# An encoder layer on eight cores: rows of x requested after tile 0 has landed, norm factors spread from one row, slope tables built later

## The chip, the cores and the metric

The kernel runs on the 8 cores of one Trainium2 chip, the same program on each. The metric is device microseconds of the slowest core, as the median of several executions. Each core has TensorE (matrix products), VectorE, ScalarE and GpSimd (elementwise work), SyncE (it issues DMAs here and waits for them), and 16 DMA engines that all its transfers share. Granted clock is the share of TensorE's full speed (2.4 GHz) that the chip allows it.

## What is computed

One layer of a bidirectional encoder, for a batch of 4 sequences of 4096 tokens of width 1024:

```
h = rmsnorm(x, mix_norm_g)                 # x / rms(x) * mix_norm_g, row by row
q, k, v, g_attn, cb, cc, ch, g_conv = split(h @ w_in)
o_attn = (softmax(q1 k1^T/8 + bias) - lam * softmax(q2 k2^T/8 + bias)) v     # bias = -slope[h] * |t - s|
o_attn = rmsnorm(o_attn, subln_g) * (1 - lambda_init) * silu(g_attn)
o_conv = cb * conv3(cc * ch) * silu(g_conv)
x = x + concat(o_attn, o_conv) @ w_out
x = x + sigmoid(rmsnorm(x, ple_norm_g) @ w_ple_gate) * (p @ w_ple_proj)
return rmsnorm(x, final_norm_g)
```

There are 4 heads, each with two sets of q and k of width 64 and one v of width 128; the slopes are 2^-2, 2^-4, 2^-6 and 2^-8.

## The kernel before

Two cores share a sequence: each gives out 2048 rows and reads all 4096 for keys and values. A row tile is 128 rows of x, 512 KB in fp32; tiles 0 to 15 are the core's own. The head of the program, `plan_projections`, norms the tiles and projects them to v, k and q; then `plan_attention` runs the scores and products of attention with the gates, the convolution and the output projections between them.

The order on every engine is one list of steps, `p.steps`. Each engine's program walks through the whole list and carries out the kinds of step that are its own, in that order, waiting on semaphores (`done(kind, key)` for a step, `ld...` for a transfer that has landed). So a step that waits holds up whatever comes behind it on the same engine.

Steps that matter here, in the order of the start:
- `load_gmix`, then `load_x` for tiles 0 to 7: requests on SyncE. Each tile has a buffer of its own (`XT`, shown as ZONE or SGA in the profile). The weights of `v` (`load_w("v")`, 1 MB as it lands, shown as WB) are requested by GpSimd as its first work.
- `g_diag`, `g_rows`, `gmix`: the 1024 factors of the mix norm are brought into all 128 partitions. They are loaded as `gcol`, 128 partitions by 8; VectorE multiplies them with an identity (`g_diag`, L1159), TensorE multiplies that with a square of ones `ones_f` in fp32 (`g_rows`, L945), and VectorE copies the two banks into `GMIX` (`gmix`, L1165).
- `sq`, `eps`, `rstd`: ScalarE sums the squares of a tile (L1516), GpSimd makes the row factors (L1642, L1647). `xn`: VectorE scales the tile with them and with `GMIX` into bf16 (L1177). `x_p`: TensorE transposes it (L938); `ht`: VectorE copies it to `HT` (L1183). `warm`: 12 small products of TensorE (L928). `values(k)`: the v projection of tile k (L909), which waits for `ht` of the tile and for the weights.
- `rows(norms, squares)` adds `sq`, `eps`, `rstd` and `xn` up to given tiles. `rows(2, 4)` stands ahead of `turned(0)`, which adds `x_p` and `ht` of tile 0: on VectorE `xn` of tile 1 comes ahead of `ht` of tile 0.
- Ahead of all steps, VectorE copies the identity to bf16 and builds the slope tables (`slope`, L1153), which the scores' bias products read from 120 us on. `t_diag` (L1210) stands after the k projections of tiles 0 to 7; `t_unit` on ScalarE (L1525) waits for it. `va` is VectorE's copy of a v projection (L1193), `kq_out` ScalarE's copy of a k or q projection (L1536). The projections take turns in five PSUM banks.
- A tile k + 8 is requested by `load_x` when the tile that had its buffer is scaled.

Of the kernel before, what the change touches and what calls it, by code (L numbers as in the profile page):

```python
# [6 lines left out]
F32 = mybir.dt.float32  # L7
# [3 lines left out]
ALU = mybir.AluOpType  # L11
# [5 lines left out]
D = 1024  # L17
NH = 4
EPS = 1e-6
SLOPES = [2.0 ** (-8.0 * (h + 1) / NH) for h in range(NH)]  # L20
# [181 lines left out]
def plan_projections(p):  # L202
# [56 lines left out]
    p.add("load_w", "v")  # L259
    for kind in ("act_ready", "g_diag", "g_rows", "gmix"):  # L260
        p.add(kind, 0)
# [18 lines left out]
    for j in range(2):  # L280
        for h in range(NH):
# [3 lines left out]
            if h % 2:  # L285
                k = 8 + 2 * j + h // 2
# [365 lines left out]
class Steps:  # L652
# [10 lines left out]
    def done(self, kind, key):  # L663
        return self.sem[kind], self.at[kind, key]
# [20 lines left out]
class Memory:  # L685


    def __init__(self, nc, es):
        def din(name, shape):
            return nc.dram_tensor(name, shape, F32, kind="ExternalInput").ap()  # L690
# [9 lines left out]
        self.wp_d = din("w_p", [128, 2, D])  # L700
        self.gmix_d = din("gmix", [128, 8])
        self.gfin_d = din("gfin", [128, D])
# [97 lines left out]
        mc = Carver(MIXCF[:], 4 * SO * 2)  # L800
        self.gcol = MIXCF[:, 0:16].bitcast(F32)
        self.SQB = [mc.take([128, 512], BF16) for _ in range(8)]
# [72 lines left out]
def row_load(k):  # L875
    return sum(row_slot(e) == row_slot(k) for e in range(k + 1))
# [25 lines left out]
def tensor_program(pe, m, p, st, ld):  # L902
# [16 lines left out]
    for kind, key in p.steps:  # L919
# [22 lines left out]
        elif kind == "g_rows":  # L942
            pe.wait_ge(*done("g_diag", 0))
            for n, b in enumerate((4, 7)):
                ins = pe.matmul(m.bank[b], lhsT=m.ones_f, rhs=m.GMIX[:, n * 512:(n + 1) * 512], start=True, stop=True)  # L945
            ins.then_inc(sem["g_rows"], 1)
# [200 lines left out]
def vector_program(dve, m, p, st, ld):  # L1147
    done, sem = st.done, st.sem
    dve.wait_ge(*done("pool_consts", 0))
    dve.tensor_copy(out=m.ident_b[:], in_=m.ident_f[:])  # L1150
    for h in range(NH):
        for r in (slice(0, 64), slice(64, 128)):
            ins = dve.tensor_scalar(out=m.slope[r, h, 64:128], in0=m.ident_f[r, r], scalar1=-SLOPES[h], scalar2=None, op0=ALU.mult)  # L1153
    ins.then_inc(sem["ident"], 1)

    for kind, key in p.steps:
        if kind == "g_diag":
            dve.wait_ge(ld.gmix, 16)
            dve.tensor_tensor(out=m.GMIX.rearrange("p (a b) -> p a b", a=8), in0=m.ident_f[:].unsqueeze(1).to_broadcast([128, 8, 128]),  # L1159
                              in1=m.gcol.unsqueeze(2).to_broadcast([128, 8, 128]), op=ALU.mult).then_inc(sem["g_diag"], 1)  # L1160

        elif kind == "gmix":
            dve.wait_ge(*done("g_rows", 0))
# [43 lines left out]
        elif kind == "t_diag":  # L1207
            dve.wait_ge(*done("iotas", 0))
            for j in range(2):
                ins = dve.tensor_scalar(out=m.T_diag[64 * j:64 * j + 64, :], in0=m.T_unit[64 * j:64 * j + 64, 384 + 64 * j:576 + 64 * j],  # L1210
                                        scalar1=-2.0, scalar2=0.0, op0=ALU.mult, op1=ALU.max)
# [538 lines left out]
def sync_program(sp, m, p, st, ld):  # L1750
    done = st.done

    for kind, key in p.steps:
        if kind == "load_x":
            k = key
            if row_load(k) > 1:
                sp.wait_ge(*done("xn", max(e for e in range(k) if row_slot(e) == row_slot(k))))
            sp.dma_start(out=m.XT[row_slot(k)], in_=m.x_d[k * 128:(k + 1) * 128, :]).then_inc(ld.x[row_slot(k)], 16)

        elif kind == "load_gmix":  # L1760
            sp.dma_start(out=m.gcol, in_=m.gmix_d).then_inc(ld.gmix, 16)

# [62 lines left out]
def _core_inputs(inputs, c):  # L1825
# [8 lines left out]
    p = p[:SO]  # L1834
# [8 lines left out]
    def by_rows(w, n):  # L1843
# [8 lines left out]
        "w_p": by_rows(inputs["w_ple_proj"][0], 2),  # L1852
        "gmix": np.ascontiguousarray(np.asarray(inputs["mix_norm_g"][0], dtype=np.float32).reshape(8, 128).T),
        "gfin": np.ascontiguousarray(np.broadcast_to(np.asarray(inputs["final_norm_g"], dtype=np.float32)[None, :], (128, D))),
# [20 lines left out]
```

## Time and profile before

| | |
|---|---|
| median of 3 runs | 832.62 us (832.38 to 833.99) |
| the profiled execution | 833.07 us |
| its span on the slowest core, 7 | 832.0 us (the others 828.4 to 830.9) |
| TensorE, products | 764.8 us busy, 92% of the span |
| ScalarE | 548.1 us, 66% |
| VectorE | 412.1 us, 50% |
| GpSimd | 241.3 us, 29% |
| chain that ended last | PE 72%, DVE 8%, ACT 7%, issue 7%, DMA 4% |

In the profile PE is TensorE, DVE VectorE, ACT ScalarE, POOL GpSimd, SP SyncE; SPq and POOLq are the issuing of DMAs. A name such as L1177 is a line of the kernel; ZONE and SGA are large buffers in which many tiles lie. The span is divided in 40 slices of 20.8 us; the first one has TensorE busy for 2 tenths, nearly all others for 8 or 9.

### The profile page before, as it was taken

To read this page: it belongs to the slowest core of one execution; us is meant where nothing else is said; L and a number is where in the kernel's file an instruction comes from. 1 tells how busy PE (TensorE), PEld (TensorE's weight loads), DVE (VectorE), ACT (ScalarE), POOL (GpSimd) and SP (SyncE) were. 2 spreads that over 40 slices of the span, in tenths; PEclk is the share of its full clock that TensorE was granted. 3 is DMA by queue.
4 is the path that set the end of the run, shared out by engine and by line. 5 is a ranking of instruction groups with operands and counts; after the bars stand their busy time and mean duration, and the time that the engine had idled before them with its cause. 6 is when DMAs were issued, how large, how long until landed. Compare 5 with 4: busy or idle time off the path is not lost.

```text
span 832.0 us, 18321 instructions; the slowest of 8 cores (828.4 to 832.0 us)
## 1 busy us (share of the span) xinstructions
PE 764.8 (92%) x6360; PEld 420.6 (51%) x6360; DVE 412.1 (50%) x674; ACT 548.1 (66%) x686; POOL 241.3 (29%) x341
## 2 busy tenths in 40 slices
PE   2999989999899899999999999999999899999995
PEld 1544434565555455555555555554555555555442
DVE  3663444223335744455558757525343434344587
ACT  3464428786566667767555557887878778887443
POOL 2476633320100412330044451304220404040122
PEclk8899999999999999999999999999999999999998
DMA  8970245441350020032000234532122023240143
GB/s 197 279 174 16 53 113 122 111 86 27 70 84 2 1 52 2 2 102 52 1 2 1 52 54 75 100 69 47 43 101 64 14 64 89 78 128 18 36 77 151
DMA packets 46839, 58.46 MB, mean 70 GB/s; under 512 B 35616, under 2 KB 35744, under 8 KB 45472
## 3 DMA queue, kind: packets, MB, share of 16 engines
q1 hardware_dynamic: 43872, 43.14, 18.4%
q0 software_dynamic: 2880, 14.16, 10.6%
q8 instruction: 55, 0.90, 0.4%
q14 instruction: 32, 0.26, 0.1%
HBM read 54.67 MB, written 8.39 MB: 76 GB/s over the span
## 4 chain that ended last, share of the span: by engine, by line
PE 72%; DVE 8%; ACT 7%; issue 7%; DMA 4%; POOL 1%; SPq 1%; DVEq 0%; ACTq 0%; POOLq 0%
PE psA L1063 16%; PE psR L1091 13%; PE psS L1031 10%; PE psR L909 9%; PE psS L909 7%; ACT ZONE L1567 5%; PE psR L914 5%; PE psR L1132 4%; DMA ZONE<-x 3%; DVE ZONE L1312 2%; PE psR L1143 1%; PE psS L1132 1%; PE psS L1027 1%; PE psA L938 1%; DVE ZONE L1177 1%
## 5 line engine op out<-in xcount | busy, mean ns | idle before, releaser
L1567 ACT ACTIVATE ZONE<-psS,bias 128x1024 bf16<-128x1024 f32 (+3 forms) x340 | 326.2, 1008 | 99.3 <-PE psS L1031 83.4
L1063 PE MATMUL psA<-VA,ZONE 128*128 128x129 bf16 x3034 | 219.0, 221 | 5.9 <-DVE ZONE L1312 3.1
L1063 PEld LDWEIGHTS psA<-VA,ZONE 128*128 128x128 bf16 x3034 | 191.4, 98 | 64.1 <-issue 19.7
L1031 PE MATMUL psS<-QT,KT 64*128 64x512 bf16 (+3 forms) x858 | 133.0, 359 | 13.7 <-ACT ZONE L1567 11.5
L1091 PE MATMUL psR<-HT,WB 128*128 128x512 bf16 x384 | 91.8, 380 | 2.2 <-DVE SGA L1387 1.3
L1567 ACT ACTIVATE ZONE<-psS,bias_own 128x1024 bf16<-128x1024 f32 (+3 forms) x69 | 65.3, 999 | 19.6 <-PE psS L1031 14.5
L1031 PEld LDWEIGHTS psS<-QT,KT 64*128 64x128 bf16 x858 | 34.3, 93 | 58.2 <-issue 35.6
L1678 POOL TENSOR_SCALAR c<-rs,neglam 128x4 f32<-128x4 f32 x15 | 6.6, 443 | 194.2 <-DVE rs L1340 194.2
L1091 PEld LDWEIGHTS psR<-HT,WB 128*128 128x128 bf16 x384 | 33.4, 97 | 52.4 <-issue 18.8
L1740 POOL TENSOR_SCALAR v<-ss 128x1 f32<-128x1 f32 x32 | 8.6, 268 | 170.5 <-ACT QT L1575 68.2
L1672 POOL TENSOR_TENSOR MIXC<-KT 128x512 bf16<-128x512 bf16 x32 | 34.2, 1071 | 62.9 <-ACT KT L1536 62.8
L1132 PE MATMUL psR<-HT 128*128 128x512 bf16 x168 | 43.8, 384 | 1.5 <-DVE HT L1479 1.0
L1479 DVE SCALAR_TENSOR_TENSOR HT<-HT,psR 128x512 f32<-128x512 f32 x20 | 13.8, 688 | 60.4 <-PE psR L1143 60.4
L1548 ACT ACTIVATE ZONE<-ZONE 128x512 f32<-128x512 f32 x32 | 20.2, 630 | 31.8 <-DVE ZONE L1286 31.8
L1516 ACT ACTIVATE ZONE<-ZONE 128x1024 bf16<-128x1024 f32 x24 | 25.3, 1053 | 19.5 <-DMA ZONE<-x 19.3
L1177 DVE SCALAR_TENSOR_TENSOR ZONE<-ZONE,rstd_all 128x1024 bf16<-128x1024 f32 x24 | 34.4, 1440 | 6.7 <-POOL rstd_all L1647 4.4
L909 PE MATMUL psR<-HT,WB 128*128 128x512 bf16 x152 | 36.4, 383 | 0.0
L1286 DVE COPY ZONE<-psR 128x512 f32<-128x512 f32 x32 | 22.1, 690 | 21.8 <-PE psR L909 13.3
L1091 PE MATMUL psR<-HT,MIXC 128*128 128x512 bf16 x128 | 30.4, 380 | 0.0
L909 PE MATMUL psR<-MIXC,WB 128*128 128x512 bf16 (+1 forms) x152 | 28.5, 334 | 1.9 <-DMA MIXC<-ZONE 1.4
L1452 DVE TENSOR_TENSOR KT<-psR,KT 128x512 f32<-128x512 f32 x12 | 8.3, 692 | 41.9 <-PE psR L914 41.9
L1642 POOL TENSOR_SCALAR v_all<-ss_all 128x1 f32<-128x1 f32 x32 | 15.1, 471 | 45.4 <-ACT ZONE L1516 44.2
(228 smaller groups left out, 1100.6 us busy)
## 6 DMA issues: line engine op xcount, KB each, us to landing
ZONE<-x SPq DMA_DIRECT2D x24, 512.0 KB, 5.5
y<-HT SPq DMA_DIRECT2D x13, 512.0 KB, 2.7
WB<-w_in POOLq DMA_DIRECT2D x6, 1024.0 KB, 10.1
SGA<-x SPq DMA_DIRECT2D x8, 512.0 KB, 14.1
KT<-x SPq DMA_DIRECT2D x8, 512.0 KB, 4.4
VA<-x SPq DMA_DIRECT2D x8, 512.0 KB, 5.1
HT<-w_g POOLq DMA_DIRECT2D x1, 2048.0 KB, 19.2
y<-ZONE SPq DMA_DIRECT2D x3, 512.0 KB, 2.6
```

Source lines behind the costliest of these rows:

```text
L909: ins = pe.matmul(bank, lhsT=lhs(c), rhs=rhs(c), start=(c == 0), stop=(c == 7))
L914: return pe.matmul(bank, lhsT=lhs, rhs=m.WOUT[c][:, half * 512:(half + 1) * 512], start=start, stop=stop)
L1031: ins = pe.matmul(m.psS[b][:, j * 512 + s0 * 128:j * 512 + s1 * 128], lhsT=m.KT[64 * j:64 * j + 64, h, kt * 128:(kt + 1) * 128], rhs=m.QT[ ...
L1063: ins = pe.matmul(m.psA[bk][:, col * 129:col * 129 + 129], lhsT=m.ET[e][:, j * 512 + sb * 128:j * 512 + (sb + 1) * 128], rhs=m.VA[:, t["h" ...
L1091: ins = pe.matmul(bank, lhsT=m.WB[buf][:, c, c0:c0 + 128], rhs=m.HT[:, c, j * 512:(j + 1) * 512], start=(c == 0), stop=(c == 7))
L1132: ins = pe.matmul(bank, lhsT=m.X1NT[turn_slot(t)][:, c, :], rhs=m.WG[:, c, cols], start=(c == 0), stop=(c == 7))
L1177: dve.scalar_tensor_tensor(out=m.XN[k % 2], in0=m.XT[row_slot(k)], scalar=m.rstd_all[:, k:k + 1], in1=m.GMIX, op0=ALU.mult, op1=ALU.mult). ...
L1286: dve.tensor_copy(out=m.GRAW[p.raw[kind, key]], in_=m.bank[p.bank[turn, key]]).then_inc(sem[kind], 1)
L1516: act.activation(out=m.JUNK, in_=m.XT[row_slot(k)], func=AF.Square, scale=1.0 / 32.0, accum_out=m.ss_all[:, k:k + 1]).then_inc(sem["sq"], 1)
L1548: act.activation(out=m.GTH, in_=m.GRAW[p.raw[raw, key]], func=AF.Tanh, scale=0.5).then_inc(sem[kind], 1)
L1567: act.activation(out=dst.rearrange("p (j q) -> p j q", j=2)[:, :, s0:s1], in_=scores, func=AF.Exp, bias=bias, scale=1.0).then_inc(sem["exp ...
L1672: pool.tensor_tensor(out=m.SQB[square_slot(block, h, j)], in0=dst, in1=dst, op=ALU.mult).then_inc(sem["kq_sq"], 1)
```

## The change

Three things. SyncE waits for tile 0 of x to have landed before it requests tile 2, so tiles 2 to 7 are requested later. The mix norm factors come as one row of 1024 in one partition of `GMIX`, and `g_rows` spreads them with products of that one row with one row of ones; `g_diag` is gone. The 8 instructions that build the slope tables move from the start of VectorE's program to the step `t_diag`, and `ident` is reached by the identity's copy alone.

```diff
-    for kind in ("act_ready", "g_diag", "g_rows", "gmix"):
+    for kind in ("act_ready", "g_rows", "gmix"):
...
-        self.gmix_d = din("gmix", [128, 8])
+        self.gmix_d = din("gmix", [1, D])
...
-        self.gcol = MIXCF[:, 0:16].bitcast(F32)
...
         elif kind == "g_rows":
-            pe.wait_ge(*done("g_diag", 0))
+            pe.wait_ge(*done("pool_consts", 0))
+            pe.wait_ge(ld.gmix, 16)
             for n, b in enumerate((4, 7)):
-                ins = pe.matmul(m.bank[b], lhsT=m.ones_f, rhs=m.GMIX[:, n * 512:(n + 1) * 512], start=True, stop=True)
+                ins = pe.matmul(m.bank[b], lhsT=m.ones_f[0:1, :], rhs=m.GMIX[0:1, n * 512:(n + 1) * 512], start=True, stop=True)
...
-    dve.tensor_copy(out=m.ident_b[:], in_=m.ident_f[:])
-    for h in range(NH):
-        for r in (slice(0, 64), slice(64, 128)):
-            ins = dve.tensor_scalar(out=m.slope[r, h, 64:128], in0=m.ident_f[r, r], scalar1=-SLOPES[h], scalar2=None, op0=ALU.mult)
-    ins.then_inc(sem["ident"], 1)
+    dve.tensor_copy(out=m.ident_b[:], in_=m.ident_f[:]).then_inc(sem["ident"], 1)
...
-        if kind == "g_diag":
-            dve.wait_ge(ld.gmix, 16)
-            dve.tensor_tensor(out=m.GMIX.rearrange("p (a b) -> p a b", a=8), in0=m.ident_f[:].unsqueeze(1).to_broadcast([128, 8, 128]),
-                              in1=m.gcol.unsqueeze(2).to_broadcast([128, 8, 128]), op=ALU.mult).then_inc(sem["g_diag"], 1)
...
         elif kind == "t_diag":
             dve.wait_ge(*done("iotas", 0))
+            for h in range(NH):
+                for r in (slice(0, 64), slice(64, 128)):
+                    dve.tensor_scalar(out=m.slope[r, h, 64:128], in0=m.ident_f[r, r], scalar1=-SLOPES[h], scalar2=None, op0=ALU.mult)
...
         if kind == "load_x":
             k = key
+            if k == 2:
+                sp.wait_ge(*ld.rows(0))
...
         elif kind == "load_gmix":
-            sp.dma_start(out=m.gcol, in_=m.gmix_d).then_inc(ld.gmix, 16)
+            sp.dma_start(out=m.GMIX[0:1, :], in_=m.gmix_d).then_inc(ld.gmix, 16)
```

SyncE at the start of the program, before the change: the load of the factors, tiles 0 to 7, then tiles 8 and up, each behind the scaling of an earlier tile.

```order
0 L1761 DMA MIXC<-gmix 128x8 [waits barrier_Pool_Activation_PE_DVE_SP_release]
1 L1758 DMA ZONE<-x 128x1024 x4
2 L1758 DMA SGA<-x 128x1024 x4
3 L1758 DMA ZONE<-x 128x1024 [waits done_xn] x4
4 L1758 DMA SGA<-x 128x1024 [waits done_xn] x2
```

And with it:

```order
0 L1757 DMA ZONE<-gmix 1x1024 [waits barrier_Pool_Activation_PE_DVE_SP_release]
1 L1754 DMA ZONE<-x 128x1024 x2
2 L1754 DMA ZONE<-x 128x1024 [waits landed_x0]
3 L1754 DMA ZONE<-x 128x1024
4 L1754 DMA SGA<-x 128x1024 x4
5 L1754 DMA ZONE<-x 128x1024 [waits done_xn] x4
6 L1754 DMA SGA<-x 128x1024 [waits done_xn] x2
```

Nothing changes places; tile 2's request has a wait of its own, and those behind it follow.

VectorE at the start of the program, before:

```order
0 L1150 CAST ident_b<-ident_f 128x128 [waits barrier_Pool_Activation_PE_DVE_SP_release,done_pool_consts]
1 L1153 TENSOR_SCALAR slope<-ident_f 64x64 x8
2 L1159 TENSOR_TENSOR ZONE<-ident_f,MIXC 128x1024 [waits landed_gmix0]
3 L1165 COPY ZONE<-psS1 128x512 [waits done_g_rows]
4 L1165 COPY ZONE<-psA2 128x512
5 L1177 SCALAR_TENSOR_TENSOR ZONE<-ZONE,rstd_all 128x1024 [waits done_rstd,done_gmix]
6 L1177 SCALAR_TENSOR_TENSOR ZONE<-ZONE,rstd_all 128x1024 [waits done_rstd]
7 L1183 COPY HT<-psA0 128x8x128 [waits done_x_p]
```

And after:

```order
0 L1150 CAST ident_b<-ident_f 128x128 [waits barrier_Pool_Activation_PE_DVE_SP_release,done_pool_consts]
1 L1156 COPY ZONE<-psS1 128x512 [waits done_g_rows]
2 L1156 COPY ZONE<-psA2 128x512
3 L1168 SCALAR_TENSOR_TENSOR ZONE<-ZONE,rstd_all 128x1024 [waits done_rstd,done_gmix]
4 L1168 SCALAR_TENSOR_TENSOR ZONE<-ZONE,rstd_all 128x1024 [waits done_rstd]
5 L1174 COPY HT<-psA0 128x8x128 [waits done_x_p]
```

The tables and the diagonal are gone from here; the scaled tile 1 (the second of the two SCALAR_TENSOR_TENSOR) still stands ahead of the copy of the turned tile 0.

VectorE behind the scaled tile 12 near 59 us, before:

```order
31 L1198 TENSOR_TENSOR ZONE<-ZONE 128x64 [waits landed_consts0]
32 L1199 TENSOR_TENSOR ZONE<-ZONE 128x64
33 L1204 TENSOR_REDUCE lamt<-ZONE 128x2 [waits done_lam_mul]
34 L1210 TENSOR_SCALAR VA<-T_unit 64x192 [waits done_iotas]
35 L1210 TENSOR_SCALAR VA<-T_unit 64x192
```

And after:

```order
29 L1189 TENSOR_TENSOR ZONE<-ZONE 128x64 [waits landed_consts0]
30 L1190 TENSOR_TENSOR ZONE<-ZONE 128x64
31 L1195 TENSOR_REDUCE lamt<-ZONE 128x2 [waits done_lam_mul]
32 L1202 TENSOR_SCALAR slope<-ident_f 64x64 [waits done_iotas]
33 L1202 TENSOR_SCALAR slope<-ident_f 64x64 x7
34 L1204 TENSOR_SCALAR VA<-T_unit 64x192 x2
```

The eight instructions for the slope tables stand between the sums for lambda and `T_diag`, whose semaphore ScalarE's `t_unit` waits for.

## Rows read from the trace of the kernel before

**Rows 1.** Chain of waits, core 7, start: start us, us, what.

```profile
1.99 13.73 DMA ZONE<-x
...
18.16 0.06 DVE ZONE L1177
...
19.36 0.70 DVE HT L1183
...
20.19 3.57 PE psR L909 x8
...
25.56 1.89 PE psS L909 x8
...
36.58 6.91 PE psS L909 x32
```

**Rows 2.** Timeline, core 7: start us, us, engine, line, operation [idle before <-releaser].

```profile
4.59 1.60 DVE L1153 TENSOR_SCALAR slope<-ident_f 64x64 f16<-64x64 f32 x8
...
6.21 1.23 DVE L1159 TENSOR_TENSOR ZONE<-ident_f,MIXC 128x1024 f32<-128x1024 f32 x1
...
7.59 2.04 PE L945 MATMUL psS<-ZONE,VA 128*128 128x512 f32 x2 [7.59 <-DVE ZONE L1159]
...
9.43 1.91 PE L945 MATMUL psA<-ZONE,VA 128*128 128x512 f32 x2
...
12.84 1.28 DVE L1177 SCALAR_TENSOR_TENSOR ZONE<-ZONE,rstd_all 128x1024 bf16<-128x1024 f32 x1
```

**Rows 3.** Requests, core 7: factors, tile 0, tile 2, tile 3's issue, weights.

```profile
1.07 0.40 SPq L1761 DMA_DIRECT2D MIXC<-gmix  x1
...
MIXC<-gmix SPq DMA_DIRECT2D x1, 4.0 KB, 2.2
...
1.52 2.53 SPq L1758 DMA_DIRECT2D ZONE<-x  x4
...
DMA to landing us min/median/max: 5.7/5.7/5.7
...
DMA to landing us min/median/max: 14.8/14.8/14.8
...
L1758 SPq DMA_DIRECT2D ZONE<-x x1: 1130/1130/1130, 2.9 to 2.9; - x1
...
L1607 POOL DMA_DIRECT2D WB<-w_in x1: 751/751/751, 1.6 to 1.6; - x1
...
DMA to landing us min/median/max: 14.0/14.0/14.0
```

**Rows 4.** DMA queues from 7 to 14 us (packets, MB, share), then a window.

```profile
q0 software_dynamic: 106, 0.87, 81.5%
q1 hardware_dynamic: 106, 0.43, 20.4%
...
3.60:4.60 1.00, 0.00 (x0) 0.00 (x0) 0.16 (x2) 0.18 (x1) 0.73 (x8) 1.00 0.08 33
```

**Rows 5.** Windows, core 7: last three columns granted clock, DMA share, GB/s.

```profile
20.00:24.00 4.00, 3.81 (x13) 1.61 (x14) 1.33 (x2) 1.29 (x3) 3.13 (x6) 0.50 1.00 354
...
25.00:26.00 1.00, 0.76 (x8) 0.37 (x6) 1.00 (x2) 0.91 (x3) 0.35 (x1) 0.99 0.99 360
```

**Rows 6.** Core 4, issue to landing: weights of `v`, tile 0, tile 1.

```profile
WB<-w_in POOLq DMA_DIRECT2D x1, 1024.0 KB, 13.4
...
DMA to landing us min/median/max: 4.7/4.7/4.7
...
DMA to landing us min/median/max: 13.1/13.1/13.1
```

**Rows 7.** Timeline, core 7, near 60 us, VectorE and ScalarE.

```profile
59.46 0.41 DVE L1210 TENSOR_SCALAR VA<-T_unit 64x192 f16<-64x192 f16 x2
...
60.69 0.69 DVE L1193 CAST VA<-psS 128x512 bf16<-128x512 f32 x1
...
65.58 0.60 ACT L1536 ACTIVATE QT<-psR 128x512 bf16<-128x512 f32 x1 [0.61 <-PE psR L909]
```

More of the change, by code:

```diff
@@ L1149, in vector_program @@
     dve.wait_ge(*done("pool_consts", 0))
-    dve.tensor_copy(out=m.ident_b[:], in_=m.ident_f[:])
-    for h in range(NH):
-        for r in (slice(0, 64), slice(64, 128)):
-            ins = dve.tensor_scalar(out=m.slope[r, h, 64:128], in0=m.ident_f[r, r], scalar1=-SLOPES[h], scalar2=None, op0=ALU.mult)
-    ins.then_inc(sem["ident"], 1)
-    for kind, key in p.steps:
-        if kind == "g_diag":
-            dve.wait_ge(ld.gmix, 16)
-            dve.tensor_tensor(out=m.GMIX.rearrange("p (a b) -> p a b", a=8), in0=m.ident_f[:].unsqueeze(1).to_broadcast([128, 8, 128]),
-                              in1=m.gcol.unsqueeze(2).to_broadcast([128, 8, 128]), op=ALU.mult).then_inc(sem["g_diag"], 1)
-        elif kind == "gmix":
+    dve.tensor_copy(out=m.ident_b[:], in_=m.ident_f[:]).then_inc(sem["ident"], 1)
+    for kind, key in p.steps:
+        if kind == "gmix":
             dve.wait_ge(*done("g_rows", 0))
@@ L1852, in _core_inputs @@
         "w_p": by_rows(inputs["w_ple_proj"][0], 2),
-        "gmix": np.ascontiguousarray(np.asarray(inputs["mix_norm_g"][0], dtype=np.float32).reshape(8, 128).T),
+        "gmix": np.ascontiguousarray(np.asarray(inputs["mix_norm_g"][0], dtype=np.float32)[None, :]),
         "gfin": np.ascontiguousarray(np.broadcast_to(np.asarray(inputs["final_norm_g"], dtype=np.float32)[None, :], (128, D))),
```

## The prediction

> **What bounds the kernel now.** I read the trace of core 7, the slowest of the eight: its span is 832.0 us, the whole profiled execution took 833.07 us, and the median of the three runs shown is 832.62 us, 0.45 us less. The change touches only the first 20 us and one moment near 60 us, so the question is which waits end last there.
>
> First the chain of waits of the start [rows 1]. Each line is a piece of work that something later waited for. It begins with the request of tile 1 of x (1.99 us), and the next 13.73 us are that tile's transfer: it lands at 15.72. Then ScalarE squares it, GpSimd makes its factor, and VectorE starts the scaled tile 1 at 18.16, 2.4 us after the landing. Behind that step in VectorE's order stands the copy of the turned tile 0 (19.36), and TensorE's first projection, `values(0)`, starts when that copy is done (20.19). The reader is to see that the mix norm factors are not in this chain at all.
>
> Second the timeline of the factor path [rows 2]: slope tables 4.59 to 6.19, the diagonal from 6.21, two fp32 products 7.59 to 11.34, two copies behind them, tile 0 scaled from 12.84 to 14.12. VectorE then has nothing until 18.16. The path is therefore 4.0 us early (18.16 less 14.12).
>
> Third the DMA views. Tile 0 takes 5.7 us from its issue to landing, tile 1 13.7 [rows 1], tile 2 14.8 (its issue, half a microsecond after tile 1's, at about 2.5: landing at 17.3), and the weights of `v` 14.0 (1.6 + 14.0 = 15.6) [rows 3]. Tile 1 is slow because its packets alternate with those of the weights: from 7 to 14 us each queue handed over 106 packets, and the weights' packets took 81.5% of the 16 engines' time, those of x 20.4% [rows 4]. Tile 1 is 128 packets of 4 KB, the weights 128 of 8 KB, and both are through at about the same moment.
>
> **Part 1: the factors as one row.** Removed: the diagonal on VectorE, 1.23 us, and the 8 slope tables ahead of it, 1.60 us. The products now wait for `pool_consts` and for the row. VectorE waits for the same constants and has done its first copy when the tables start at 4.59 [rows 2], so the products may start at about 4.5 instead of 7.59 if the row has landed: 3.1 us sooner. The old factor load took 2.2 us from an issue at 1.07 [rows 3], which is 3.3 us; the new one moves as many bytes (4 KB) to one partition, and the trace has no load of that form, so I bound its landing between 3.3 us and tile 0's own 7.2 us (1.52 + 5.7) and take 3.3, since 4 KB is the same amount. Two products of one row: between nothing and the 2.04 + 1.91 us of the products of 128 rows [rows 2]; I take the full price, because they stream the same 512 columns each. The Trainium skill, "TensorE: Matmul & The Clock Gate" (Step-by-step: what each phase is for), says the weight load scales with columns and that the number of rows doesn't matter, and that throughput is set by the columns streamed; no row here has a product of one partition to compare it with.
>
> So tile 0 is scaled about 3.1 us sooner, 9.7 to 11.0, and turned at 11.2. What is late next is unchanged: VectorE's next instruction is the scaled tile 1 at 18.16, then the copy at 19.36. The 3.1 us become 7.1 us of slack, and **the gain on the path is 0**. Even with the row at 7.2 us the path would end as early as before. If tile 1's transfer were no cover, the gain would be at most these 3.1 us.
>
> Two by-products. The transposed tile 0 and the 12 warming products come 3.1 us sooner too, so TensorE idles longer before `values(0)`. The granted clock is 0.50 of full speed, its lower level (1.2 GHz), from 20 to 24 us and 0.99, the upper one (2.4 GHz), from 25 on [rows 5]: `values(0)` runs wholly at the lower level today, 3.57 us against 1.89 for `values(1)` [rows 1], so a longer idle time takes nothing more. The rise comes some 4.8 us after `values(0)` begins; a microsecond more or less of it costs or gives back half a microsecond, and I keep 0.7 us both ways in the range. And tile 8 of x can be requested when tile 0 is scaled, at 11 instead of 14.1 us; it queues behind tile 7 in both kernels: 0.
>
> **Part 2: tiles 2 to 7 requested when tile 0 has landed.** The wait stands on SyncE. Queued behind it are the requests of tiles 2 to 7 and, further on, of tiles 8 and up; nobody else issues from there at this time. Tile 0 lands at 7.2 us, so tile 2 is requested at about 7.3 instead of 2.5, and six issues later, none of them longer than the 1.13 us of tile 3's today [rows 3], tile 7 before 14. The queue is not empty in the meantime: tile 1's packets are in it until 14 to 15 us [rows 4]. Tiles 2 to 7 can't move before that in either kernel. Cost: 0.
>
> What it may bring is an earlier tile 1. Bounds: in the engines' time there is a hole from 3.6 to 4.6 us, with a DMA share of 0.08 [rows 4], while tile 0's packets are still to move and tile 3's issue hangs for 1.13 us [rows 3]. If the later requests cause it, it goes: at most 1.0 us for tile 0. Core 4 shows what then arrives at tile 1: its tile 0 takes 4.7 us and its tile 1 13.1, that is 1.0 and 0.6 us less than on core 7 [rows 1, 3, 6]. At the other end the hole has another cause and tile 1 gains nothing, or is up to 0.3 us later for the traffic of six requests in its own time. Core 4 makes the same requests at the same times and has its tile 0 a microsecond sooner, which speaks for another cause, so I stay near the lower end: **-0.3 us**. The Trainium skill, "DMA: Bandwidth & Descriptors" (Queues, rings and completion order), says that each engine consumes a ring's descriptors in ring order; by that rule requests behind tile 1 don't hold it up and the gain would be 0, a total 0.3 us above mine. No row here has tried it.
>
> **Part 3: slope tables at `t_diag`.** The 8 instructions, 1.60 us [rows 2], now stand on VectorE ahead of `T_diag` at 59.46. Behind them: the absolute value of `T_unit` on ScalarE, 1.6 us later than now, then three squares, and the copy of the first q projection at 65.58; on VectorE the copies of `values(8)` to `(11)` from 60.69 [rows 7]. Who waits: ScalarE was idle for 0.61 us before the first q copy, so that copy is 1.0 us late; its bank comes round again only five projections on, and TensorE's 1.8 us for a projection leave ScalarE 1.2 us to catch up behind each copy of 0.60. VectorE's copy of `values(8)` ends at 61.38, now 63.0, and its bank is wanted by the second q projection, about 65.4 (the first ends just ahead of its copy at 65.58): cover of 2.4 us. Cost 0; without that cover 1.6 us.
>
> **Sum:** 833.07 - 0.3 = 832.8 for a profiled execution; less 0.45 that is **832.3 us** as median. The gain at 20.19 would carry to the end: behind it the chain is made of TensorE's own products, as the 32 in a row at 36.58 [rows 1], weights and later tiles of x being requested on work that moves along.
>
> **Rivals.** *Tile 1 overtakes the weights.* If tile 0 is through before the weights' packets start, tile 1 moves at full rate instead of sharing. Then it lands by 12 us, `values(0)` waits for the weights (15.6) and runs about 4.4 us sooner; but the copy of the turned tile 1 stands behind the scaled tile 2, whose start follows its landing (17.3) by the 2.4 us that tile 1 shows, so it is done near 21.7 (17.3 + 2.4 + 1.3 + 0.7) and `values(1)` starts at 21.8 instead of 25.56: -3.8 us, 828.8. For it: a microsecond of hole. Against it: on core 4 the weights come sooner as well, 13.4 us to landing against 14.0 [rows 6, 3], so both gain together. A part of this, -1.7 us or more, counts as this case: 0.15.
>
> *The late requests run the queue dry (the other side).* Place: SyncE's wait. If tile 1 were through before tile 2's packets can come (7.3 us at the earliest), or if these were slow to start, tiles 2 to 7 would land later by up to the 4.8 us of lost head start. Tile 2 could be scaled by 17.3 + 2.4 + 1.3 = 21.0, and TensorE has no time to turn it before `values(0)` ends at 23.76, so 2.8 us are free; 2.0 us would remain, 834.6 (832.6 + 2.0). It decides as soon as tile 2 lands after 20.1. Against it: the 106 packets each up to 14 us. With `T_diag`'s 1.6 us reaching TensorE as its smaller companion: 0.08.
>
> *The change doesn't do what it says*: the factor row lands late, past 7.2 us, or the products of one row are as slow as before and no sooner. Slack takes it: time as forecast, part of the middle case.
>
> **How the numbers follow.** A measurement here tells about 0.2% from no change, 1.7 us. The forecast case (tile 1's landing moved by -1.0 to +0.3 us, clock 0.7 us either way) gives 831.0 to 833.6: 0.77. Faster by over 0.2%: 0.15. Slower: 0.08. The range reaches a little into the faster case for partial overtaking and up to the spread of the runs shown: 830.3 to 833.9.
>
> **What would show it.** In the changed kernel's timeline: the fp32 products at about 4.5, tile 0 scaled by 11, and then VectorE idle until tile 1's factor near 18: part 1 right. Tile 1's issue to landing at 13 to 14 us, tile 2 landing near 17: part 2 right. The first q projections without waits for VectorE or ScalarE near 65: part 3 right. Wrong if `values(0)` starts before 18.5 (tile 1 overtook), or after 21, or if a wait for DMA stands before the squares of tiles 3 to 7.

## The result and the profile after

The changed kernel took 829.84 us (median of 6 runs, 827.56 to 830.44), the kernel before in the same comparison 833.25 us (6 runs, 832.38 to 834.05). The ratio is 0.9955, 95% interval 0.9940 to 0.9970: 3.4 us or 0.45% faster, where 832.3 us, 0.3 us of gain, was forecast. Some executions of either kernel run several per cent longer with the cores of a die at a lower granted clock; the medians, ratios and means here leave them out.

The profiled execution took 830.02 us; its slowest core is core 1. Its timeline, against [rows 2]:

```profile
4.58 2.04 PE L945 MATMUL psS<-ZONE,VA 1*128 1x512 f32 x2 [4.58 <-POOL VA L1616]
...
6.42 1.91 PE L945 MATMUL psA<-ZONE,VA 1*128 1x512 f32 x2
...
9.83 1.28 DVE L1168 SCALAR_TENSOR_TENSOR ZONE<-ZONE,rstd_all 128x1024 bf16<-128x1024 f32 x1
...
17.81 1.28 DVE L1168 SCALAR_TENSOR_TENSOR ZONE<-ZONE,rstd_all 128x1024 bf16<-128x1024 f32 x1 [6.69 <-POOL rstd_all L1641]
```

The products of one row start 3.0 us sooner and take as long as those of 128 rows (2.04 and 1.91 us in both kernels); tile 0 is scaled at 9.83, and VectorE then stands idle for 6.69 us until tile 1's factor is there. The chain of waits of the same core, against [rows 1]:

```profile
1.90 13.48 DMA ZONE<-x
...
19.01 0.69 DVE HT L1174
...
19.84 3.57 PE psR L908 x8
...
25.04 1.89 PE psS L908 x8
```

It is the chain of before, shorter by 0.35 us. Over the eight cores `values(0)` starts at 19.89 us in the median, before at 20.13. So the head of this profile shows almost nothing of the gain, and two things are to be explained: why, and where the gain came from.

**A measure that helps.** The time is that of the slowest of eight cores, and the cores of one execution lie up to 10 us apart (826.5 to 836.6 us in e6's profile), so I also use the mean of the eight spans, averaged over the runs, against the same mean of the kernel before on the same chip. Every run below is compared in this way ("mean core"), with a 95% interval. In the comparison above the profiled execution has a mean core of 828.0 us, the other five of the same kernel 825.0 to 826.0. The profile caught an untypical one. Its own mean is 1.7 us under that of the profile before (829.8). Followed along ScalarE's instructions (mean of the eight cores), 0.2 us of this is there at 36 us, 0.4 more comes between 130 and 150 us, and 1.0 near 290 us, where theory A below looks.

### The profile page after: what moved, and what is told of

Read it like the earlier page. It is cut to its first block, busy times and chain, and to the rows that moved or that the text cites. A ratio compares the mean times of both kernels' runs of the same rounds, so it can differ in the third digit from the quotient of the medians.

```text
span 828.9 us, 18321 instructions; the slowest of 8 cores (826.9 to 828.9 us)
## 1 busy us (share of the span) xinstructions
PE 763.3 (92%) x6360; PEld 420.0 (51%) x6360; DVE 410.4 (50%) x673; ACT 548.7 (66%) x686; POOL 242.8 (29%) x341
## 4 chain that ended last, share of the span: by engine, by line
PE 71%; DVE 8%; issue 7%; ACT 6%; DMA 5%; POOL 2%; SPq 0%; DVEq 0%; ACTq 0%; POOLq 0%
PE psA L1063 16%; PE psR L1091 13%; PE psS L1031 10%; PE psR L908 9%; PE psS L908 6%; PE psR L913 5%; ACT ZONE L1561 5%; PE psR L1132 4%; DMA ZONE<-x 3%; DVE ZONE L1306 2%; DMA ZONE<-w_in 1%; PE psR L1143 1%; PE psS L1132 1%; PE psS L1027 1%; POOL MIXC L1666 1%
## 5 line engine op out<-in xcount | busy, mean ns | idle before, releaser
L1561 ACT ACTIVATE ZONE<-psS,bias 128x1024 bf16<-128x1024 f32 (+3 forms) x340 | 326.6, 1009 | 97.2 <-PE psS L1031 81.2
L1561 ACT ACTIVATE ZONE<-psS,bias_own 128x1024 bf16<-128x1024 f32 (+3 forms) x69 | 65.4, 1001 | 19.7 <-PE psS L1031 14.5
L1510 ACT ACTIVATE ZONE<-ZONE 128x1024 bf16<-128x1024 f32 x24 | 25.3, 1054 | 17.6 <-DMA ZONE<-x 17.2
L1280 DVE COPY ZONE<-psR 128x512 f32<-128x512 f32 x32 | 22.1, 690 | 21.8 <-PE psR L908 13.3
L1636 POOL TENSOR_SCALAR v_all<-ss_all 128x1 f32<-128x1 f32 x32 | 15.5, 484 | 44.8 <-ACT ZONE L1510 43.6
## 6 DMA issues: line engine op xcount, KB each, us to landing
HT<-w_g POOLq DMA_DIRECT2D x1, 2048.0 KB, 17.9
```

The costliest lines, as they stand in the source:

```text
L1280: dve.tensor_copy(out=m.GRAW[p.raw[kind, key]], in_=m.bank[p.bank[turn, key]]).then_inc(sem[kind], 1)
L1510: act.activation(out=m.JUNK, in_=m.XT[row_slot(k)], func=AF.Square, scale=1.0 / 32.0, accum_out=m.ss_all[:, k:k + 1]).then_inc(sem["sq"], 1)
L1561: act.activation(out=dst.rearrange("p (j q) -> p j q", j=2)[:, :, s0:s1], in_=scores, func=AF.Exp, bias=bias, scale=1.0).then_inc(sem["exp ...
```

## The experiments

### Clock, wait or row

Four theories. **A**: the gain is granted clock. TensorE idles 3.1 us ahead of its first transposes of the attention outputs, and on 7 of 8 cores before, 2 of 8 after, its clock then fell to 0.50 near 290 us, for 3.4 us or, on one core of each, 6.8. On core 7 before:

```profile
288.00:291.00 3.00, 0.34 (x3) 0.37 (x4) 2.01 (x3) 1.96 (x3) 2.71 (x4) 1.00 0.01 3
291.50:294.50 3.00, 3.00 (x20) 1.58 (x18) 0.72 (x1) 1.04 (x2) 0.00 (x0) 0.50 0.53 87
```

(windows: time, busy time of PE, PEld, DVE, ACT and POOL, granted clock, DMA share, GB/s). First three us nearly without work, then a stretch at half clock. From 280 to 310 us ScalarE's instructions take 29.95 us on a core that had one stretch of 3.4 us and 28.39 on one that had none: 1.57 us. **B**: the wait on SyncE makes later transfers run better. **C**: the row of factors does it. **D**, formed after the first four runs, is told there.

`e1_wait_only` (the wait alone, on the kernel before):

```diff
+            if k == 2:
+                sp.wait_ge(*ld.rows(0))
```

> The kernel before with one edit: SyncE waits for tile 0 ahead of the request of tile 2. Theory A (what the changed kernel gained beyond its head is granted clock: the low stretches near 290 us came on 7 of 8 cores before and on 2 of 8 after, 1.57 us each, by where TensorE's idle time of 3.1 us ahead of its first transposes of line 1071 falls): tile 0 lands 3.7 to 4.5 us after its request instead of 4.7 to 6.1, values(0) starts 0.2 to 0.3 us sooner; the time is 0.2 to 2 us under the kernel before, 831.2 to 833.0, and goes with the number of cores that show a low stretch near 290 us. Theory B (the wait lets the later tiles of x and the work on them run better between 25 and 150 us, 1 us by 150 us): the whole gain of 3.4 us is here, about 829.9, and ScalarE's instructions lie 0.7 to 1.0 us sooner at 150 us. Theory C (the row of factors does it): 833.3, no change.

Measured: ratio 0.9986 (0.9972 to 0.9999), mean core -1.0 us (0.5 either way); `values(0)` at 20.36 in the median of its profile, no sooner. Nor does tile 0 land sooner, as was expected: it takes 4.8 to 6.2 us from its issue, 4.7 to 6.1 before.

`e2_no_wait` (those two lines taken out of the changed kernel):

> The changed kernel without SyncE's wait; the row of factors and the later slope tables stay. Theory A: the head ends as before (values(0) within 0.1 us of the kernel before), tile 0 lands as before, 4.7 to 6.1 us after its request; the time is that of the kernel before, 832.7 to 833.8, unless the low stretches near 290 us are fewer than 7 of 8 by chance. Theory B: 833.3, nothing gained anywhere. Theory C: about 829.9, with the whole gain.

Measured: 0.9975 (0.9953 to 0.9996), mean core -2.1 us (0.7); `values(0)` in its profile at 20.13, as before. Tile 0 takes 3.5 to 5.0 us here, so its earlier landing goes with the row and not with the wait. Neither B nor C has the whole gain.

`e3_before_filled` and `e4_after_filled`, the same edit on either kernel, where L1071 (before) transposes:

```diff
+            if key == 0:
+                for _ in range(12):
+                    pe.matmul(bank, lhsT=m.ident_b[:], rhs=m.HT[:, 0, 0:512], start=True, stop=True)
             pe.wait_ge(*done("end_on" if key == LAST else "on", key))
```

> The kernel before with 12 products of 128x512 into the bank of the first transposes of line 1071, put on TensorE ahead of their wait, so that the idle time of 3.1 us there (284 to 288 us) is worked through. Theory A: no core shows a low stretch between 284 and 297 us; ScalarE's instructions after 300 us lie 1.5 us sooner against those at 280 us than in the kernel before; time 831.2 to 832.0 (1.3 to 2 us under). Theory B: the low stretches have no part in the result, and the time stays within 0.3 us of 833.3, or is later by what the products delay.

> The changed kernel with the same 12 products. Theory A: little is left to win, since 2 of 8 cores had the low stretch: 829.0 to 829.9, and the difference to the kernel before with the products is 1.3 to 2.2 us instead of 3.4. Theory B: the difference between the two kernels stays 3.4 us with the products in both.

Measured: e3 0.9992 (0.9977 to 1.0007), mean core -0.6 us (0.6); e4 0.9947 (0.9931 to 0.9962), mean core -4.3 us (0.5). No core has a low stretch near 290 us in either, and the two kernels are still 3.7 us apart. In e3's core 7 the same place reads

```profile
288.96 2.75 PE L1071 MATMUL psR<-HT,ident_b 128*128 128x512 bf16 x12 [1.47 <-DVE ZONE L1289]
```

and the transposes start at 291.54, 4.0 us after TensorE's last product ahead of them; without the filling they start 3.1 us after it. The 12 products, themselves held up for 1.47 us, give back 0.9 of the 1.57 us. Theory A falls as the cause of the gain: the clock is worth 0.6 us here and is not what separates the kernels, though chance in it made up most of the difference between the first two profiles. A later profile (e15) shows a low stretch between 283 and 293 us on 7 of 8 cores with a mean core of 825.4 us; the profile before also has 7, and 829.8.

But e4's profile had what the first one lacked: tile 1 of x squared at 12.21 to 13.31 us (15.15 to 15.86 in the first) and `values(0)` at 17.32.

### How much of x is there when the weights start

That gave **theory D**. Beside the weights' packets x moves 0.06 MB per us (0.43 MB in the 7 us of [rows 4]); before they come, 0.34 (0.68 MB in 2 us, below). So tile 1's landing should depend on how much of x has moved before the weights' first packet. That is 0.37 to 0.48 MB over the cores before and 0.44 to 0.48 in the first profile of the changed kernel, which is why their tiles 1 come together (squared at 15.2 to 16.2 and 15.2 to 15.9), and 0.63 to 0.76 in e4. The queues from 3 to 5 us, core 7 (packets, MB, share of 16 engines), first the kernel before:

```profile
q1 hardware_dynamic: 57, 0.23, 59.0%
```

then the first profile of the changed kernel:

```profile
q1 hardware_dynamic: 122, 0.43, 54.6%
q0 software_dynamic: 16, 0.13, 41.7%
```

q1 is x, q0 the weights. Twice as much of x, but the weights are in by then (their first packet at 4.2 us, here, and at 5.70 before). Now the second profile of the same changed kernel:

`e5_after_again`:

> The changed kernel as it is, profiled once more. Theory D (how much of tiles 0 and 1 of x has been fetched when the weights' first packets start sets when tile 1 lands, and so values(0); the first profile of the changed kernel, with 0.44 to 0.48 MB of x moved before them, was an unusual execution, its mean core 828.0 us where its five other runs have 825.0 to 826.0): 0.6 to 0.8 MB before the first weights packet, tile 1's squares at 12.2 to 13.5 us, values(0) at 16.5 to 18 us; time 829.3 to 830.4, mean core 825 to 826.3. Theory A (granted clock alone): tile 1's squares again at 15.1 to 15.9, and a mean core near 826 with no low stretch near 290 us on most cores.

```profile
q1 hardware_dynamic: 182, 0.68, 90.9%
q0 software_dynamic: 4, 0.03, 18.9%
```

Three times as much. Tile 1 is squared at 12.08 to 13.13 us, `values(0)` starts at 17.01 in the median, 3.1 us sooner than before. Time 0.9959 (0.9945 to 0.9972), mean core -3.5 us (0.4). Its core 1:

```profile
12.90 1.06 ACT L1510 ACTIVATE ZONE<-ZONE 128x1024 bf16<-128x1024 f32 x1 [5.13 <-DMA ZONE<-x]
...
15.20 1.28 DVE L1168 SCALAR_TENSOR_TENSOR ZONE<-ZONE,rstd_all 128x1024 bf16<-128x1024 f32 x1 [4.08 <-POOL rstd_all L1641]
...
17.23 3.19 PE L908 MATMUL psR<-WB,HT 128*128 128x512 bf16 x8 [3.67 <-DVE HT L1174]
...
17.81 1.06 ACT L1510 ACTIVATE ZONE<-ZONE 128x1024 bf16<-128x1024 f32 x1 [3.76 <-DMA ZONE<-x]
...
22.21 1.89 PE L908 MATMUL psS<-WB,HT 128*128 128x512 bf16 x8
```

The last two lines are tile 2's squares and `values(1)`, which starts at 22.3 in the median of the cores, 25.3 before. What is gained here reaches the end: ScalarE's instruction that stands at 36.0 us before (mean of the cores) comes 3.0 us sooner in e5, and the one at 810.8 us comes 2.9 us sooner.

Why does x start faster? The first packets, 2.0 to 2.6 us, core 7, before:

```profile
DMA packets 144, 0.00 MB, mean 7 GB/s; under 512 B 144, under 2 KB 144, under 8 KB 144
```

and after:

```profile
DMA packets 10, 0.04 MB, mean 61 GB/s; under 512 B 1, under 2 KB 1, under 8 KB 10
```

The old request of the factors, 128 partitions by 8 numbers, is 128 packets of 32 bytes ahead of tile 0 (the other 16 of the 144 are semaphore updates). They themselves are gone by 2.34 us; the hole in the transfers of x that [rows 4] show from 3.6 to 4.6 us follows them. The Trainium skill, "DMA: Bandwidth & Descriptors" (Rules for kernel authors), says that the shape of the tile in the partitions decides this: the same bytes are 128 small descriptors for 128 partitions, and 16 large ones for a single partition once software has split the load. The trace agrees on the 128. The unsplit row here moved as one packet of 4096 bytes.

`e6_column_and_wait` (the changed kernel with the factors in their old form, which brings back the diagonal and the wide products; the request in its edit):

```diff
-            sp.dma_start(out=m.GMIX[0:1, :], in_=m.gmix_d).then_inc(ld.gmix, 16)
+            sp.dma_start(out=m.gcol, in_=m.gmix_d).then_inc(ld.gmix, 16)
```

> The changed kernel with the factors in their old form alone: requested as 128 rows of 32 bytes, multiplied into the 128x128 ones by VectorE, and summed by products of 128 rows. SyncE's wait and the late slope tables stay. Theory D with the small packets as cause: x moves 0.10 to 0.13 MB in the microsecond from 3 us on, as before (0.25 to 0.27 in the changed kernel), under 0.5 MB before the weights start, tile 1's squares at 15.2 to 16.2 us; mean core 829.0 to 830.3, time 832.3 to 833.8, the gain of the change mostly gone. If it is the wait or the late tables instead: mean core near 826, time near 830.

Measured: 1.0004 (0.9984 to 1.0024), mean core -0.6 us (0.6), tile 1 squared at 15.61 to 16.61, `values(0)` at 20.71; x from 3 to 5 us on core 7:

```profile
q1 hardware_dynamic: 40, 0.16, 49.8%
```

The gain is gone: 2.9 us in the mean core against e5 beside it. Tile 0 is requested at 1.51 us, in e5 at 1.46, so it isn't a later request. To part the request from the rest of that form, `e13_after_small` puts only the small packets back, into bytes that nobody reads:

```diff
+            sp.dma_start(out=m.gcol, in_=m.gmix_d.rearrange("o (p b) -> (o p) b", b=8)).then_inc(ld.gmix, 16)
             sp.dma_start(out=m.GMIX[0:1, :], in_=m.gmix_d).then_inc(ld.gmix, 16)
```

> The changed kernel plus one request ahead of the row of factors and of tile 0: the same 4 KB of factors once more, as 128 pieces of 32 bytes, into bytes that nobody reads; the factor products wait for both. Theory D with the small pieces as cause: x starts 0.4 us later and moves 0.10 to 0.15 MB in the microsecond from 3 us on and 0.15 to 0.2 from 4 us on (0.26 and 0.36 in the changed kernel), under 0.5 MB before the weights start, tile 1's squares at 15.2 to 16.5 us; mean core 829 to 830.5, time 832.5 to 834. If only the place of the factors' work on the engines counts: x as in the changed kernel but 0.4 us later, tile 1's squares at 12.5 to 13.5, mean core 826.5 to 827.3, time 830 to 831.

Measured: 1.0001 (0.9986 to 1.0015), mean core -0.6 us (0.7), tile 1 squared at 14.88 to 16.82, `values(0)` at 20.40. On core 7 from 3 to 5 us, after which tile 0 is squared only at 14.52:

```profile
q0 software_dynamic: 26, 0.21, 104.7%
q1 hardware_dynamic: 12, 0.05, 7.5%
```

One request of 4 KB in 128 pieces takes the gain in the time away; in the mean core it costs 1.9 us against e14 below, on the same chip. On the odd cores it did more than forecast: the weights' packets came first (2.99 to 3.50 us) and tile 0 waited beside them. The added request also moves tile 0's own from 1.5 to 2.0 us, and no run adds a request of one piece in its place; e6, with no request more, answers for that.

`e9_before_third` (the kernel before, its factors requested behind tiles 0 and 1):

```diff
-    p.add("load_gmix", 0)
     for k in range(8):
         p.add("load_x", k)
+        if k == 1:
+            p.add("load_gmix", 0)
```

> The kernel before with one edit: the request of the factors (still 128 rows of 32 bytes) goes out behind tiles 0 and 1 instead of ahead of tile 0. Theory D with the small packets as cause (they hold up the first packets of x): x moves 0.25 to 0.36 MB per microsecond between 3 and 5 us instead of 0.12 to 0.15, 0.6 MB or more before the weights' first packet, tile 1's squares at 11.5 to 13.5 us, mean core 1.5 to 3 us under the kernel before, time 830.5 to 832.5. If the form of the product or the work of VectorE on it is what counts: tile 1's squares at 15.2 to 16.2, mean core 830.5, time 833.5 to 834.6, as before, or more where tile 0's values now wait for the factors.

Measured: 1.0066 (1.0042 to 1.0090), mean core +4.2 us (0.5). Half of the expectation held: tile 1 comes even sooner than forecast, squared at 7.31 to 8.89, and from 3 to 5 us core 7 has

```profile
q1 hardware_dynamic: 213, 0.81, 107.4%
```

The other half failed. The same core from 8 to 12 us:

```profile
q0 software_dynamic: 73, 0.60, 102.9%
q1 hardware_dynamic: 73, 0.00, 2.3%
```

A piece of 32 bytes gets its turn after a packet of the weights, one for one. The factors land at the end of the weights and `values(0)` starts at 25.66:

```profile
15.92 1.23 DVE L1160 TENSOR_TENSOR ZONE<-ident_f,MIXC 128x1024 f32<-128x1024 f32 x1 [9.74 <-DMA MIXC<-gmix]
```

### Holding the weights back

If x needs its head start, let the weights wait for tile 0 (`e7_after_w_late` on the changed kernel, `e8_before_w_late` on the one before):

```diff
-    load_w("v")
     pool.memset(m.ident_f[:], 0.0).then_inc(sem["ident_0"], 1)
...
     pool.memset(m.ones_f, 1.0).then_inc(sem["pool_consts"], 1)
+    pool.wait_ge(*ld.rows(0))
+    load_w("v")
```

> The changed kernel with GpSimd's first weights request held until tile 0 has landed (about 6 us instead of 1.56). Theory D: x has the transfers to itself, tiles 0 and 1 (1.05 MB) are there by 7 us, the weights land 10 to 11 us after their request at 16 to 17 us; values(0) starts at 16.3 to 17.3 us on all cores, 2.5 to 3.5 us sooner than in the first profile of the changed kernel and no later than in its better executions; time 828.8 to 830.2. Rival W (the weights bound it: they come so much later that values(0) waits for them beyond what tile 1 gains): values(0) at 18 us or later, time 830.5 to 832.

> The kernel before with the same one edit, GpSimd's first weights request held until tile 0 has landed. Theory D: x has 0.5 to 0.9 MB before the weights start, tile 1's squares at 9 to 12 us instead of 15.2 to 16.2, and values(0) then waits for the weights at 16 to 17.5 us instead of 19.5 to 20.6: mean core 2 to 3.5 us under the kernel before, time 830 to 831.5. Rival W: no gain, 833 to 834.5. Theory A: the time goes with the low stretches near 290 us and not with tile 1.

Measured: e7 1.0016 (1.0003 to 1.0029), e8 1.0041 (1.0022 to 1.0060), mean core +0.2 (0.5) and +2.8 us (1.2). Rival W holds, and both are some 3 us slower than even it said (e7 834.9 us, e8 837.2). In e7 tile 1 is squared at 6.78 to 8.87, but the weights' first packet comes at 10.1 to 12.6 us in e7, after a request at 5.6 to 7.1, and TensorE waits for them:

```profile
23.05 1.44 PE L908 MATMUL psR<-WB,HT 128*128 128x512 bf16 x3 [10.64 <-DMA WB<-w_in]
```

The weights need their early request as much as x its early packets.

### What is late next

`e10_after_third` (the row of factors requested third), `e11_after_ht_first` (`turned(0)` ahead of `rows(2, 4)`, so that VectorE copies tile 0's transposes before it scales tile 1), `e12_after_both`:

> The changed kernel with the row of factors requested behind tiles 0 and 1. Theory D: tile 0's first packets come 0.4 us sooner, so 0.1 MB more of x is there before the weights start; tile 1's squares 0.5 to 1.5 us sooner than in the changed kernel (11 to 12.5 us), values(0) 0.5 to 1.5 us sooner where the weights allow it; mean core 825 to 826.3, time 828.5 to 830. Rival: x's packets take turns with the row's transfer anyway and nothing moves, 829.8 to 830.7.

> The changed kernel with VectorE's copy of tile 0's transposes (ht 0) put ahead of its scaling of tile 1 (xn 1), so that the first values product waits for the weights and no longer for tile 1's factor. Both theories: values(0) starts when the weights have landed, at 15 to 16 us instead of 16.5 to 18; what follows waits for xn 1, so that 0 to 1.5 us of it reaches the end. Time 828.3 to 830.3.

> Both edits of the two runs before this one on the changed kernel: the row of factors requested third, ht 0 ahead of xn 1. Theory D: the two gains add in part, since tile 1 sets the second product once the weights set the first; mean core 824.5 to 826, time 827.8 to 829.8.

Measured: 0.9958 (0.9941 to 0.9974), 0.9963 (0.9948 to 0.9978) and 0.9962 (0.9943 to 0.9980); mean core -4.1, -3.8 and -3.8 us (0.6 to 0.8). With the row third, tile 1 is squared at 7.31 to 8.56 and `values(0)` starts at 17.57; with `ht` first at 16.54. None can be told from e5. Tile 2 is late next: it lands at 16.3 to 17.8 us in e5, e10 and e11 alike (16.9 to 17.9 before), and `values(1)`, behind its scaling on VectorE, starts at 22.3, 21.9 and 21.8. Further on TensorE can run ahead of the later tiles of x, as core 2 of e14 shows, whose `values(0)` starts at 16.6:

```profile
34.14 1.06 ACT L1511 ACTIVATE ZONE<-ZONE 128x1024 bf16<-128x1024 f32 x1 [5.21 <-DMA ZONE<-x]
...
38.95 0.59 PE L908 MATMUL psS<-WB,HT 128*128 128x512 bf16 x1 [4.28 <-DVE HT L1178]
```

TensorE stands 4.28 us, and its clock is at 0.50 from 37.65 to 44.48 us. At 50 us it and core 6, which pauses for 3.52 us, are 6.9 and 5.6 us behind the median of the six other cores of e14. Why it met these two alone isn't shown.

### The wait and the tables once more

`e15_no_wait_again` (e2 profiled again) and `e14_after_early_tables` (the changed kernel with the slope tables back at the head):

> The changed kernel without SyncE's wait, profiled once more. If its first profile (0.41 to 0.51 MB of x before the weights' first packet, tile 1's squares at 15.2 to 16.2 us, mean core 829.8 where its eleven other runs have 826.8 to 830.2) was the rarer kind of execution, this one shows 0.6 to 0.8 MB and tile 1's squares at 12 to 14 us, mean core 827 to 829. If the wait is what keeps the requests behind tile 1 from holding up its packets, it shows the late kind again, tile 1's squares at 15 us or later, and a mean core 1.5 to 2.5 us above the changed kernel.

> The changed kernel with the slope tables back at the head of VectorE's program. They lie beside the wait for the row and the products (VectorE's first copy comes at 8.44 us), so the head stays as it is, and the 0.6 to 0.8 us that ScalarE is late at its first q copies is gone, of which 0.3 to 0.4 at most reach the end: mean core 826.3 to 827.0, time 829.9 to 830.7, the same as the changed kernel. If the early tables delay the factors: values(0) and the end 0.5 to 1 us later, 830.5 to 831.5.

Measured: e15 0.9983 (0.9966 to 1.0000), mean core -2.2 us (0.7), tile 1 squared at 12.00 to 13.19, `values(0)` at 16.91: its head is that of e5, so the wait isn't what lets tile 1 come early. What the wait does show up in lies near 140 us, where ScalarE waits for a tile of x. Core 3 of e2, without the wait:

```profile
145.58 1.06 ACT L1510 ACTIVATE ZONE<-ZONE 128x1024 bf16<-128x1024 f32 x1 [2.15 <-DMA ZONE<-x]
```

and of the first profile of the changed kernel, with it:

```profile
144.96 1.06 ACT L1510 ACTIVATE ZONE<-ZONE 128x1024 bf16<-128x1024 f32 x1 [1.26 <-DMA ZONE<-x]
```

From ScalarE's exponential that starts at 138.33 us there (L1561) to this line it takes 7.0 to 7.3 us, mean of the cores, in all six kernels without the wait, and 6.3 to 6.8 in twelve of the thirteen profiles with it (7.1 in e4).

e14: 0.9986 (0.9974 to 0.9998), mean core -2.5 us (0.6), `values(0)` at 16.58. e6, with late tables, and e1, with early ones, otherwise alike, have mean cores of -0.6 (0.6) and -1.0 (0.5). No run shows a gain or a loss by the tables that its interval doesn't cover.

### The version they point to

`e16_after_control` is the changed kernel a third time, `e17_third_and_filled` the edits of e10 and e4 together, on the same chip:

> The changed kernel a third time, as the control for the run beside it on the same chip. Theory D: 0.6 to 0.8 MB of x before the weights' first packet and tile 1's squares at 12 to 13.2 us, as in e5; mean core 3 to 4.6 us under the kernel before, time 829.3 to 830.8, or 1.3 us less on a chip where the kernel before is that much faster.

> The changed kernel with the row of factors requested behind tiles 0 and 1 (e10) and the 12 products in TensorE's idle time of 3.1 us ahead of the first transposes of line 1071 (e4). Both had a mean core 0 to 0.6 us under the changed kernel. If the gains add: 0.5 to 1.2 us under the changed kernel beside it in the mean core, 0.3 to 1 us in the time. If the slowest of eight cores is set by other low stretches (near 170, 220 and 660 us): no difference in the time, within 0.3 us.

Measured: e16 0.9975 (0.9959 to 0.9991), mean core -2.8 us (0.5); its profile is again of the kind of the first, tile 1 squared at 15.07 to 16.15, and again the longest mean core of its runs, 827.8 us against 825.4 to 827.0. e17: 828.64 us median, 0.9947 (0.9927 to 0.9967), mean core -4.5 us (0.5), 1.7 us under the control beside it. It is the fastest version by these means; in the time its interval and the control's overlap. No core of its profile has a low stretch near 290 or 660 us; its cores:

```profile
core 0: 821.7 us, clock 0.997
...
core 5: 826.4 us, clock 0.997
```

## Why the prediction was wrong

**Right.** Part 1's timeline: products at 4.58 (forecast 4.5) at the price of 128 rows, tile 0 scaled at 9.83 to 11.1 (9.7 to 11.0), then idle; nothing of it is on the path. Part 2, wait: the lower end of its bounds, since alone the wait moves neither tile 0 nor `values(0)` forward (e1); the 0.3 us that the sum took for it didn't come there. By the order of the ring that the Trainium skill's "DMA: Bandwidth & Descriptors" (Queues, rings and completion order) states, the gain was to be 0, and at `values(0)` the trace agrees: 20.36 us in e1, 20.13 before. Part 3: in the first profile the first q copy came 0.6 us later in the median of the cores and the second no later.

**Wrong.** The step that failed is the pricing of the factors' request. Part 1 took the load as equal work because both forms move 4 KB, and counted only when it lands, not what its 128 packets do to the requests queued behind it. So the sum let tile 1's landing move by -1.0 to +0.3 us, and it moved by some 3: 11.9 to 13.0 us in e5, 15.1 to 16.1 before. The rows for it were on the table: [rows 4] show the hole from 3.6 to 4.6 us. Part 2 weighed the later requests against "another cause" and left that cause unnamed. It is the request ahead of tile 0 (e6, e13); the row, with the tables moved, is worth 2.1 and 2.2 us of the mean core without the wait (e2, e15).

**A rival with its condition misread.** "Tile 1 overtakes the weights", 0.15 at 828.8 us, is what happens in e5: `values(0)` before 18.5 us was its mark, and it is at 17.0; `values(1)`, behind tile 2 as the rival had it, starts at 22.3 (forecast 21.8). Its price was nearly right (3.8 us; 3.4 measured). It was held unlikely because tile 1 and the weights come sooner together on core 4. In e5 they part: tile 1 lands some 3 us sooner and the weights at 15.5 to 16.9 us, before at 14.9 to 15.9. What goes with it in all profiles is how much of x has moved before the weights' first packet: 0.31 to 0.49 MB in e6, 0.62 to 0.78 in e5.

**The wait.** Alone it gives 1.0 us (0.5) in the mean core, and the forecast had 0.3, through `values(0)`. It doesn't come through there (e1, e15). Some 0.6 us of it are the shorter stretch near 140 us, which no term of the prediction had; why a wait at the start shortens it isn't shown. How much it adds to the row isn't settled: 2.8 and 3.5 us (e16, e5) stand against 2.1 and 2.2 (e2, e15) without it, but these are from four chips with intervals of 0.4 to 0.7, and on one chip e14, with the wait and early tables, is only 0.3 us ahead of e15.

**Still open**: what in the 128 small packets delays x by a microsecond after they are through; why the weights' first packet comes at 4.2 to 4.8 us in some executions and at 4.8 to 5.5 in others (2 of 3 profiles of the changed kernel are of the first kind, and that of e2, but those of e4, e11, e14 and e15, whose requests start alike, are of the second; the mean cores of the other runs suggest that the first is the rarer one); what the moved tables cost, between -1 and +1 us.

## What to carry to other kernels

A small load ahead of a large one on the same queue cost 2 to 3 us here by its packets, not by its bytes: try it as one row before asking whether its own path matters. In another place, behind the large one, it can end up on the path itself (e9). A single profile can show a kind of execution that the timed runs mostly don't have: compare its spans with theirs before explaining a difference from it. And a transfer that shares the engines is worth watching from its first packet on, since a head start of 0.3 MB here was 3 us later.

## What was not expected of the hardware

- Pieces of 32 bytes take turns one for one with the weights' packets of 8 KB: 73 and 73 in 4 us on core 7 (e9).
- Holding the weights' request back by 4 to 5.5 us moved their first packet by 5 to 7.5 us (e7 against e5).
- A product of one row in fp32 takes as long as one of 128 rows, 2.04 and 1.91 us.
- Idle time of 3.1 us on TensorE was followed on many cores by 3.4 us at 0.50 of the clock, worth 1.57 us, and on some by 6.8 us. Filling it with products removed these stretches in e3, e4 and e17.
